# Three one-pass products in place of each fp32 product in the gated and the last eight output units

**Trace summary.** One profiled execution on the slowest core, in us unless ns is written; L12 is line 12 of the kernel. 1 busy time (PEld: TensorE's weight loads), 2 busy tenths in 40 slices (PEclk: granted clock), 3 DMA queues, 4 the chain that ended last, 5 costly groups with the idle time before them and its releaser, 6 DMA issues.

```text
span 744.0 us, 12109 instructions; the slowest of 8 cores (728.0 to 744.0 us)
## 1 busy us (share of the span) xinstructions
PE 592.3 (80%) x4776; PEld 393.6 (53%) x4776; DVE 466.8 (63%) x727; ACT 238.6 (32%) x472; POOL 280.6 (38%) x425
## 2 busy tenths in 40 slices
PE   1644448788999889998898865969887878899994
PEld 0110115454688777777686534657556667454441
DVE  6989973673451256767793984897695898700104
ACT  2670352254582111101011213634263643410201
POOL 1001736737378511111224999957243142000000
PEclk9985559999999999999999997988998999999998
DMA  7989798998712678777869899965896984399971
GB/s 204 320 275 271 234 288 270 229 292 261 227 61 73 179 228 218 246 229 228 250 148 334 261 307 272 294 224 162 244 295 201 300 297 152 77 309 262 357 272 56
DMA packets 74963, 175.01 MB, mean 235 GB/s; under 512 B 8693, under 2 KB 29429, under 8 KB 74009
## 3 DMA queue, kind: packets, MB, share of 16 engines
q1 hardware_dynamic: 55194, 138.45, 62.3%
q10 hardware_dynamic: 14688, 20.39, 8.9%
q0 software_dynamic: 5024, 15.41, 5.9%
HBM read 152.12 MB, written 22.09 MB: 234 GB/s over the span
## 4 chain that ended last, share of the span: by engine, by line
PE 38%; DMA 33%; DVE 16%; issue 4%; SPq 4%; ACT 4%; ACTq 1%; DVEq 0%
DMA gate_w<-in_ada_gate 12%; DMA ada_buf<-in_ada_mod 7%; PE ps L683 6%; DMA x_in<-in_xT 4%; PE ps L671 4%; PE ps L514 4%; PE ps L720 4%; DMA X<-u_scr 4%; PE ps L515 3%; PE ps L516 3%; PE ps L636 3%; DVE x_in L1309 3%; PE ps L548 2%; PE ps L824 2%; PE ps L646 2%
## 5 line engine op out<-in xcount | busy, mean ns | idle before, releaser
L514 PE MATMUL ps<-h,w_hi 128*128 128x512 f32 (+1 forms) x384 | 144.1, 375 | 13.1 <-DVE w_lo L1292 13.0
L515 PE MATMUL ps<-h,w_hi 128*128 128x512 f32 (+1 forms) x384 | 139.4, 363 | 0.0
L516 PE MATMUL ps<-h,w_lo 128*128 128x512 f32 (+1 forms) x384 | 138.6, 361 | 0.0
L514 PEld LDWEIGHTS ps<-h,w_hi 128*128 128x128 f32 x384 | 74.0, 193 | 42.6 <-issue 21.9
L516 PEld LDWEIGHTS ps<-h,w_lo 128*128 128x128 f32 x384 | 73.9, 192 | 11.6
L515 PEld LDWEIGHTS ps<-h,w_hi 128*128 128x128 f32 x384 | 74.4, 194 | 10.7
L548 PE MATMUL ps<-ada_buf,cs 128*2 128x256 f32 x512 | 47.7, 472 | 40.6 <-DMA ada_buf<-in_ada_mod 34.9
L860 ACT ACTIVATE w_hi<-w_raw 128x512 fp32r<-128x512 f32 (+1 forms) x32 | 22.0, 689 | 152.6 <-DMA w_raw<-in_w_ssm 116.5
L720 PE MATMUL ps<-X,E 128*128 128x160 f32 x256 | 45.3, 339 | 22.0 <-issue 12.8
L636 PE MATMUL ps<-w,h_own 128*128 128x512 f32 x128 | 58.1, 595 | 1.6 <-DMA w<-in_w_z 1.6
L720 PEld LDWEIGHTS ps<-X,E 128*128 128x128 f32 x256 | 43.1, 221 | 27.7 <-issue 16.6
(11 more groups left out here) (272 smaller groups left out, 1109.0 us busy)
## 6 DMA issues: line engine op xcount, KB each, us to landing
ada_buf<-in_ada_mod SPq DMA_DIRECT2D x64, 512.0 KB, 6.9
gate_w<-in_ada_gate SPq DMA_DIRECT2D x32, 512.0 KB, 6.0
w<-in_w_z SPq DMA_DIRECT2D x32, 512.0 KB, 8.8
w<-in_out_w SPq DMA_DIRECT2D x32, 512.0 KB, 9.9
x_in<-in_xT SPq DMA_DIRECT2D x8, 1280.0 KB, 18.8
et_scr<-et_out POOLq DMA_DIRECT2D x32, 256.0 KB, 6.3
ET<-et_scr ACTq DMA_DIRECT2D x16, 512.0 KB, 9.9
w<-in_w_pool SPq DMA_DIRECT2D x16, 512.0 KB, 8.1
```

The lines of the kernel that those rows point to most:

```text
L514: pe.matmul(dst, wh, ah, start=start, stop=False, skip_group_check=True)
L515: pe.matmul(dst, wh, al, start=False, stop=False, skip_group_check=True)
L516: return pe.matmul(dst, wl, ah, start=False, stop=stop, skip_group_check=True)
```

**Timings so far.**

| | us |
|---|---|
| median of three executions (749.37, 750.69, 760.3) | 750.69 |
| the profiled execution's own time | 745.84 |
| its span on the slowest core (core 7) | 744.0 |
| spans of the eight cores | 728.0 to 744.0 |
| TensorE busy, of the span | 592.3 (80%) |
| VectorE busy | 466.8 (63%) |
| ScalarE busy | 238.6 (32%) |
| first matmul of the end (line 683) | 636.8 |
| first gated product (line 671) | 669.6 |
| last block of output products begins (line 824) | 719.6 |

**Computes.**

```python
y = jax.nn.gelu(y + d_skip * u_ssm)                     # (tokens, 1024)
y1, y2 = jnp.split(y @ glu_w + glu_b, 2, axis=-1)       # glu_w: 1024 x 2048
ssm_out = y1 * jax.nn.sigmoid(y2)
branch = jnp.concatenate([pool_out, ssm_out], axis=-1) * jax.nn.silu(z)
mix = branch @ out_w                                    # out_w: 2048 x 2048
x = x + gate[:, None] * mix
return _rmsnorm(x, final_g)
```

**Patch.** The weights of the eight gated units and of output units 8 to 15 are no longer multiplied as fp32. ScalarE rounds each half of a unit after it has landed, VectorE subtracts to get the remainder, and TensorE makes three one-pass products of each 512 columns. The activations are split in the same way: `y_hi`, `y_lo` for the gated units and `br_hi`, `br_lo` for the output units. There are three buffers of rounded weights and a remainder buffer for each slot. ScalarE rounds ten units before the sigmoid, one between the branch copies and the gate copies, and five after those. The block taken column by column shrinks from four units to three. SyncE's loads and the conditions they wait for are as before. Buffer declarations are cut here.

```diff
--- before.py
+++ after.py
-LAST = 4
+LAST = 3
+HIS = 3
...
@@ -264,6 +277,9 @@
         FILL = len(UNITS)
 
         UNITS += [("out", k, 0) for k in range(7)] + [("glu", k, 0) for k in range(8)] + [("out", k, 0) for k in range(7, 16)]
+
+        PARTED = [u for u in range(FILL, len(UNITS)) if UNITS[u][0] == "glu" or UNITS[u][1] >= 8]
+        PART = {u: n for n, u in enumerate(PARTED)}
 
         WEIGHTED = [u for u, x in enumerate(UNITS) if x[0] not in ("pool_turn", "pool_mix", "branch_turn")]
         TURN = {u: n for n, u in enumerate(WEIGHTED)}
@@ -610,9 +626,24 @@
                     mm = pe.transpose(ps[:, 6 + k // 4, 128 * (k % 4):128 * (k % 4 + 1)], rows[:, c0 + 128 * k:c0 + 128 * (k + 1)], ident[:, :])
                 return mm
 
+            def products(u, first, last):
+
+                kind, i, _ = UNITS[u]
+                pe.wait_ge(sm("end_lo_ready"), 2 * PART[u] + 1 + (first >= 2))
+                high, low = (y_hi[:, i, :], y_lo[:, i, :]) if kind == "glu" else (br_hi[:, i - 8, :], br_lo[:, i - 8, :])
+                bank, end = (4, 7) if kind == "glu" else (0, KT - 1)
+                w_high, w_low = w_hi3[PART[u] % HIS], w_lo3[SLOT[u]]
+                for n in range(first, last):
+                    cols = slice(NB * n, NB * (n + 1))
+                    pe.matmul(ps[:, bank + n, :], high, w_high[:, cols], start=False, stop=False)
+                    pe.matmul(ps[:, bank + n, :], high, w_low[:, cols], start=False, stop=False)
+                for n in range(first, last):
+                    mm = pe.matmul(ps[:, bank + n, :], low, w_high[:, NB * n:NB * (n + 1)], start=False, stop=i == end)
+                return mm
+
             def unit(u):
                 kind, i, j = UNITS[u]
-                if u in TURN:
+                if u in TURN and u not in PART:
                     w = w3[SLOT[u]]
                     pe.wait_ge(sm(f"half_loaded{SLOT[u]}"), 16 * (LOADS[u] + 1))
 
@@ -665,10 +696,10 @@
                 elif kind == "glu":
                     if i == 0:
                         glu_bias(2, 4)
-                    for n in range(4):
-                        if n == 2:
-                            middle(mm)
-                        mm = pe.matmul(ps[:, 4 + n, :], yT[:, i, :], w[:, NB * n:NB * (n + 1)], start=False, stop=i == 7)
+                    for half in range(2):
+                        if half:
+                            mm.then_inc(sm("half_used"), 1)
+                        mm = products(u, 2 * half, 2 * half + 2)
                 else:
                     if i == 0:
                         pe.wait_ge(sm("brT_ready"), 1)
@@ -676,11 +707,15 @@
                         pe.wait_ge(sm("own_copied"), NQ)
                         pe.wait_ge(sm("e_ready"), 2 * NQ)
                     if i == 8:
-                        pe.wait_ge(sm("brT_ready"), 2)
-                    for n in range(4):
+                        pe.wait_ge(sm("br_lo_ready"), 1)
+                    for n in range(4) if i < 8 else ():
                         if n == 2:
                             middle(mm)
                         mm = pe.matmul(ps[:, n, :], brT[:, i, :], w[:, NB * n:NB * (n + 1)], start=i == 0, stop=False)
+                    for half in range(2) if i >= 8 else ():
+                        if half:
+                            mm.then_inc(sm("half_used"), 1)
+                        mm = products(u, 2 * half, 2 * half + 2)
                 mm.then_inc(sm("unit_used"), 1)
 
             def glu_bias(first, last):
@@ -690,7 +725,7 @@
                     pe.wait_ge(sm("strip_evicted"), NQ)
                     pe.wait_ge(sm("y_evicted"), NBAT)
                 else:
-                    pe.wait_ge(sm("yT_ready"), 2)
+                    pe.wait_ge(sm("y_lo_ready"), 2)
                 for n in range(first, last):
                     pe.matmul(ps[:, 4 + n, :], ones[0:1, :], glub[0:1, NB * n:NB * (n + 1)], start=True, stop=False)
 
@@ -700,7 +735,7 @@
                 if half == 0:
                     pe.wait_ge(sm("brT_ready"), 1)
                 else:
-                    pe.wait_ge(sm("yT_ready"), 1)
+                    pe.wait_ge(sm("y_lo_ready"), 1)
                 for t in range(L):
                     mm = pe.transpose(ps[:, 6 + t // 4, 128 * (t % 4):128 * (t % 4 + 1)],
                                       ysb[:, t, half, :, :].rearrange("p h q -> p (h q)"), ident[:, :])
@@ -818,10 +853,7 @@
 
             for n in range(4):
                 for u in range(FILL + 24 - LAST, FILL + 24):
-                    if n in (0, 2):
-                        pe.wait_ge(sm(f"{'half' if n == 0 else 'unit'}_loaded{SLOT[u]}"), 16 * (LOADS[u] + 1))
-                    i = UNITS[u][1]
-                    mm = pe.matmul(ps[:, n, :], brT[:, i, :], w3[SLOT[u]][:, NB * n:NB * (n + 1)], start=False, stop=i == KT - 1)
+                    mm = products(u, n, n + 1)
                 mm.then_inc(sm("out_done"), 1)
 
 
@@ -1042,7 +1074,7 @@
 
                 act.wait_ge(sm("y_turned"), half + 1)
                 for n in range(2):
-                    e = act.activation(yT[:, GQ * half:GQ * (half + 1), :].rearrange("p g (c t) -> p t g c", t=L)[:, 4 * n:4 * n + 4, :, :],
+                    e = act.activation(y_hi[:, GQ * half:GQ * (half + 1), :].rearrange("p g (c t) -> p t g c", t=L)[:, 4 * n:4 * n + 4, :, :],
                                        ps[:, 6 + n, :].rearrange("p (t g c) -> p t g c", t=4, g=GQ)[:, :, :, 0:OC], ACT.Copy)
                 e.then_inc(sm("yT_ready"), 1)
 
@@ -1123,16 +1155,32 @@
             entry_states(NBAT - 1)
             gelu(NBAT - 1)
             y_out(1)
+
+            def end_hi(m):
+
+                u = PARTED[m]
+                if m >= HIS:
+                    act.wait_ge(sm("unit_used"), PARTED[m - HIS] + 1)
+                for half in range(2):
+                    cols = slice(D // 2 * half, D // 2 * (half + 1))
+                    act.wait_ge(sm(f"{'unit' if half else 'half'}_loaded{SLOT[u]}"), 16 * (LOADS[u] + 1))
+                    act.activation(w_hi3[m % HIS][:, cols], w3[SLOT[u]][:, cols], ACT.Copy).then_inc(sm("end_hi_ready"), 1)
+
+            for m in range(8 + HIS - 1):
+                end_hi(m)
             act.wait_ge(sm("unit_used"), FILL + 15)
             for n in range(2):
                 act.activation(sg[:, NB * n:NB * (n + 1)], ps[:, 6 + n, :], ACT.Sigmoid).then_inc(sm("sg_ready"), 1)
             act.wait_ge(sm("branch_turned"), 1)
             for n in range(2):
-                e = act.activation(flat(brT[:, 8 + 4 * n:12 + 4 * n, :]), ps[:, 6 + n, :], ACT.Copy)
+                e = act.activation(flat(br_hi[:, 4 * n:4 * n + 4, :]), ps[:, 6 + n, :], ACT.Copy)
             e.then_inc(sm("brT_ready"), 1)
+            end_hi(8 + HIS - 1)
             for n in range(4):
                 act.wait_ge(sm("gate_spread"), n + 1)
                 act.activation(gate_bc[:, NB * n:NB * (n + 1)], ps[:, 4 + n, :], ACT.Copy).then_inc(sm("gate_ready"), 1)
+            for m in range(8 + HIS, len(PARTED)):
+                end_hi(m)
             for n in range(4):
                 act.wait_ge(sm("y_added"), n + 1)
                 if n > 0:
@@ -1566,13 +1614,37 @@
                     scan(NBAT - 1)
 
             assert pooled_at <= min(q for q in range(NQ) if FILL_BEFORE[q + 1] == FILL)
+            for half in range(2):
+                dve.wait_ge(sm("yT_ready"), half + 1)
+                for n in range(2):
+                    hi, lo = (t[:, GQ * half:GQ * (half + 1), :].rearrange("p g (c t) -> p t g c", t=L)[:, 4 * n:4 * n + 4, :, :] for t in (y_hi, y_lo))
+                    e = TT(lo, ps[:, 6 + n, :].rearrange("p (t g c) -> p t g c", t=4, g=GQ)[:, :, :, 0:OC], hi.bitcast(f32), ALU.subtract)
+                e.then_inc(sm("y_lo_ready"), 1)
+
+            def end_lo(m):
+
+                u = PARTED[m]
+                for half in range(2):
+                    cols = slice(D // 2 * half, D // 2 * (half + 1))
+                    dve.wait_ge(sm("end_hi_ready"), 2 * m + half + 1)
+                    TT(w_lo3[SLOT[u]][:, cols], w3[SLOT[u]][:, cols], w_hi3[m % HIS][:, cols].bitcast(f32), ALU.subtract).then_inc(sm("end_lo_ready"), 1)
+
+            for m in range(8 + HIS - 1):
+                end_lo(m)
             for n in range(2):
                 dve.wait_ge(sm("sg_ready"), n + 1)
                 cols = slice(NB * n, NB * (n + 1))
                 link(TT(sg[:, cols], ps[:, 4 + n, :], sg[:, cols], ALU.mult))
                 e = TT(zs[:, PW + NB * n:PW + NB * (n + 1)], zs[:, PW + NB * n:PW + NB * (n + 1)], sg[:, cols], ALU.mult)
             e.then_inc(sm("branch_ready"), 1)
-
+            dve.wait_ge(sm("brT_ready"), 2)
+            for n in range(2):
+                part = slice(4 * n, 4 * n + 4)
+                e = TT(br_lo[:, part, :].rearrange("p k t -> p (k t)"), ps[:, 6 + n, :], br_hi[:, part, :].bitcast(f32).rearrange("p k t -> p (k t)"),
+                       ALU.subtract)
+            e.then_inc(sm("br_lo_ready"), 1)
```

(15 more changed lines are left out.)

**Effect.** Slower: a run takes 0.54% more time than it did.

Over 21 executions each, the changed kernel took 752.01 us against 749.37 us before (medians); the ratio is 1.0054, with a 95% interval of 1.0034 to 1.0075. It is slower by about 4 us by that ratio. In some executions of any of these kernels the cores of one die show a lower granted clock and the time is some per cent longer, and the ratios leave these out, so that they are not the quotients of the medians. I compare stages counted from the first gated product, and read core 7 of the changed kernel, the core read before, beside its core 2, which had the shortest gating of the eight.

The account below looks back on a forecast made before the run. TensorE was taken to bound the end, with transfers and ScalarE/VectorE behind it: output unit 8 near 708 us, eight units 22.1 us plus about 1, TensorE ending near 731 instead of 733.6, unchanged end; 748 us expected, between 742 and 753.

Parts of the forecast that it names:

- TensorE bounds the end, and a unit in three passes takes 2.76 us instead of 3.44: From 637 to 733.6 us TensorE never lacks work; sixteen units at 2.76 us would give back 10.9 us if alone.
- The gated units catch up with the transfers and lose most of their gain: From 656 to 690 us a megabyte takes 3.9 us at 267 GB/s, so most of the gated units' gain becomes waiting.
- ScalarE's rounding of the tenth unit puts the sigmoid near 700 us, one microsecond late, and output unit 8 near 708 us: Before the sigmoid: begins near 700 instead of 699.03 us; VectorE remainders add 1 to 1.5 us; next unit near 708, not 705.8.
- Nothing on the clock: The prediction priced TensorE's products at 0.23 us per 512 columns and had no term for a lower clock.
- Eight units and the end in 23.1 us: Last eight output units: 22.1 us instead of 27.5, plus about 1 us for the last one's parts; TensorE ends near 731.
- The slow side: Sigmoid waits for weights in late-freed slots, last three units pay loads, rounding, subtraction in turn; 5 us each, about 758 us.

**Why the prediction was wrong.**

It said 748 us, between 742 and 753, and no change clear of 2%. The measured 752.01 us lies inside that range and within 2% of 749.37 us; wrong was the side. A small gain was forecast, and the kernel is 0.54% slower, an effect clear of its noise (ratio 1.0034 to 1.0075). The step that failed is the price of the stretch between the last gated product and output unit 8, here called the gating (with output unit 7 in it): the forecast let it grow by about 2 us, and it grew by 6.7 to 10.4 us.

The main cause of the measured outcome is ScalarE's program order at the gating. ScalarE rounds the first two of the last eight output units before it takes the sigmoid. It therefore waits for four half transfers and rounds each (1.06 us), and only then loads the sigmoid's table (1.28 us). The sigmoid began 7.5 us after the last gated product on core 7 and about 4 us on core 2, where it had been 0.1 us. TensorE waited idle for 7.3 and 4.1 us and came back at half clock. The gating took 13.7 to 17.4 us instead of 7.0. With the sigmoid moved ahead of those units, in ScalarE's order and VectorE's, and nothing else changed, the gating took 8.1 us on core 2 and the kernel 747.11 us, ratio 0.9933 (0.9896 to 0.9971). With only the gated units split it took 746.24 us (ratio 0.9930 to 0.9987); with only the output units split, two of them ahead of the sigmoid, 753.22 us (0.9997 to 1.0071).

Point by point:

- *TensorE bounds the end, and a unit in three passes takes 2.76 us instead of 3.44.* The pace is right: without waits and at the full clock the starts are 0.23 us apart there too. The bound is not: TensorE stood idle for 4.1 and 7.3 us in the gating.
- *The gated units catch up with the transfers and lose most of their gain.* Wrong for this kernel. They went from 29.4 to 23.8 us on core 2, with no idle time of TensorE, and to 25.8 us on core 7, with 1.5 us idle. The expected 8 x 0.68 = 5.4 us was there in full, or 3.6 us of it. The six slots let the transfers run ahead while TensorE works on the output units before, a lead that I had not counted: on core 7 ScalarE rounded four gated halves in one go from 663.55 us, 5.9 us ahead of the first gated product. In ScalarE's rows the waits for single gated halves are about 1 us, and the long ones (2.7 and 1.7 us) come at output units 8 and 9. The lead can run out: with the sigmoid moved ahead, two cores needed 28 us for the gated units, little less than the 29.4 before.
- *ScalarE's rounding of the tenth unit puts the sigmoid near 700 us, one microsecond late, and output unit 8 near 708 us.* This is the step that failed. The order was seen, but the wait from the last gated product to the sigmoid was put at about 1 us and measured 4 to 7.5 us. Two parts were missing. The faster gated units end earlier while the transfers behind them come hardly earlier, so their gain turns into a wait here: on core 7 the gated products ended 3.6 us earlier than before, but the last half that ScalarE rounds ahead of the sigmoid landed at 700.4 us, where it had landed at 699.7. It was issued 3.9 us earlier (684.87 instead of 688.73) and took 15.5 us to land instead of 11.0; the forecast had 10. On the other seven cores it took 9.8 to 13.3 us. And the table load came onto the path, since the Copy activations now lie between the idle time and the sigmoid. On core 7 the sigmoid began at 702.8 us instead of 700, output unit 8 at 712.7 instead of 708, and TensorE ended at 738.1 instead of 731: of these 7.1 us, 2.8 lie ahead of the sigmoid, 1.9 between it and output unit 8, and 2.4 behind.
- *Nothing on the clock.* The forecast took every product at full speed. On core 7 the transposes took 1.97 instead of 1.09 us, the two pairs of gate products 2.08 instead of 1.13 us each, and output unit 8 took 4.8 instead of 2.76 us: about 4.8 us in all by those rows. Not all of that is loss, since the second pair also waits for VectorE. With TensorE kept at work through the wait by six added fp32 products, which count one unit four times in half of the output's columns, the kernel took 752.93 us (ratio 0.9993 to 1.0072) and the gating was shorter by 0.8 to 2.0 us on cores with the same wait for the sigmoid, so this is the smaller part of the loss. The Trainium skill, "TensorE: Matmul & The Clock Gate", section "What's actually happening", says that the array falls to 1.2 GHz when idle; the trace agrees, with a granted clock of 0.50 behind the 7.3 us of idle time. Idle time is not needed for it, as the last section shows.
- *Eight units and the end in 23.1 us.* They took 25.4 us: 2 us from the slow unit, and 1.05 us of waiting for the last unit's remainder, which the forecast had as about 1 us.
- *The slow side.* The sigmoid behind weights that come late was named rightly, but with 5 us there and 5 us more at the last three units, 758 us in all. The reason given, slots that TensorE frees late, is not what the rows show: on core 7 the slot was free and the transfer issued 15.5 us before it landed. The last three units waited about 1 us, and the gated and output units gave back 3.6 to 5.6 and 2.3 us.

For the stages from the first gated product on, the sum is -1.2 us on core 2 (-5.6, +6.7, -2.3) and +4.6 us on core 7 (-3.6, +10.4, -2.2); the other six are 1.0 to 2.2 us above the 64.0 us that seven of the eight cores needed before. The mean over the eight cores is 1.4 us more than before. The metric is the slowest core, and the spans of all cores show two parts. Over the 18 executions behind the ratio the mean core's span is 740.8 us, against 739.3 over 27 executions of the kernel before, taken with the experiments: 1.5 us more, by 0.5 to 2.4. The slowest core's is 750.2 against 747.3, so 2.9 us more. About half of this loss is therefore in every core's work, as in the stages above, and the rest is a wider distance from the mean core to the slowest (9.5 us instead of 8.0, a difference of 0.2 to 2.8); what widens it stays open. With the sigmoid first the mean core's span is 733.3 us and the slowest core's 742.9.

**What to carry to other kernels.**

When an engine gets preparatory work ahead of a step on the critical path, look at its place in that engine's order as well as at its length. Here four roundings of 1.06 us cost 4 to 7.5 us, because each waited for a transfer: put the step first, and the rounding of later weights behind it. A stage made faster ends before the data for the next one is there, so price the wait behind it from the stage's new end to the landing of the transfers, and not by the old start times. Look for the table load, too: a Copy put between an idle time and a sigmoid pulled 1.28 us onto the path.

**What the runs showed of the hardware.**

The granted clock fell although TensorE had almost always worked. With the sigmoid first, about 1.5 us of idle time in an 8.1 us gating was followed by 0.64 in the next 4.6 us; with added products through the wait, 0.86 and 1.44 us of idle time were followed by 0.61 in 4.4 us. In both, the drop came after the idle time was over, in dense three-pass products. It doesn't take idle time: in the kernel before, a gating with 0.15 us idle kept 1.00 on core 7, but on core 0 the same gating was followed by 0.69 in the stretch from 696 to 700 us, in dense fp32 products. And at the start of its gated units core 7 of that kernel shows 0.73 (third from the end in the row) with TensorE busy for all of the 4 us:

```profile
668.00:672.00 4.00, 4.00 (x7) 1.34 (x6) 0.00 (x0) 0.00 (x0) 0.00 (x0) 0.73 1.04 260
```

What TensorE did just before was eight records of products with a one-row operand (the bias, 3.69 us), and in the gating eight transposes and eight records of one-row products. Whether these bring the clock down was not tried.

A table load cost what its row says. The Trainium skill, "ScalarE: Activation LUTs", section "What ACT_TABLE_LOAD costs", gives about 1283 ns and a drain of about 1380 ns more for each switch. Here the first is seen, 1.28 us. The second is not: the load began 0.02 us after the last Copy had ended, at 701.50, and the sigmoid 0.01 us after the load.
